# Two-layer encoder step: the mixture-of-experts combine worked by token tile, with the rows of the pairs summed in PSUM and the last layer's output stored from the same block

## What was changed

All eight half-tile groups of pair rows are read into four tile buffers of their own, with every read issued at the start. VectorE adds only the upper four of a token's rows to the lower four. The four rows that are left are each multiplied by the identity on TensorE, as ordinary matmuls that accumulate in PSUM, on top of the shared product of the same token tile, which is computed first. One VectorE pass per tile then adds PSUM times gate to `xT`. In layer 1 the same block turns the finished tiles back, ScalarE copies them out, and two row buffers feed the stores; the separate store block is gone.

```diff
 def combine(g, l):
-        yt, ys = g.sb("yt", [P, 2, 8, D], c), g.sb("ys", [P, 8, 256], c)
+        yt, ys = [g.sb(f"yt{tt}", [P, 2, 4, D], c) for tt in range(4)], g.sb("ys", [P, 8, 256], c)
+        rows = [g.sb(f"rows{b}", [P, D], c) for b in range(2)] if last_layer else None
+        STORES = [0, 1, 4, 2, 3]
...
-                for i in range(1, 5):
-                    t0 = TILES[ORDER[i]][0]
-                    if i >= 3:
-                        sp.wait_ge(t_done, i - 1)
-                    sp.dma_start(yt[:, i % 2], pair_rows[t0:t0 + P]).then_inc(y_in[i % 2], 16)
+                for tt in range(4):
+                    t0 = TILES[tt][0]
+                    for h in range(2):
+                        for a in range(2):
+                            sp.dma_start(yt[tt][:, a, 2 * h:2 * h + 2], pair_half[t0:t0 + P, a, 2 * h:2 * h + 2]
+                                         ).then_inc(y_in[tt][h], 16)
+                if last_layer:
+                    for i, tt in enumerate(STORES):
+                        t0, n = TILES[tt]
+                        sp.wait_ge(copied, 2 * i + 2)
+                        dst = O["y_prompt"][0, t0:t0 + n, :] if tt < 4 else O["y_sample"][0]
+                        sp.dma_start(dst, rows[i % 2][0:n]).then_inc(stored[i % 2], 16)
...
-                            last = pe.transpose(g.ps[:, 2 + i % 2, j * P:j * P + P], yt[:, i % 2, 0, j::KT], g.ident[:])
-                for i in range(4):
-                    shared_down(2 * i)
-                    shared_down(2 * i + 1)
-                    turn(i)
-                turn(4)
+                def shared_down(tt):
+                    t0, n = TILES[tt]
+                    per_bank = 512 // n
+                    for j in range(KT):
+                        for k in range(2):
+                            pe.matmul(space(tt, j), g.w2s[:, k, j::KT], g.hid[:, k, t0:t0 + n],
+                                      start=(j % per_bank == 0 and k == 0), stop=False)
+                def turn(tt):
+                    for h in range(2):
+                        pe.wait_ge(summed, 2 * tt + h + 2)
+                        for b in (2 * h, 2 * h + 1):
+                            for j in range(KT):
+                                last = pe.matmul(space(tt, j), yt[tt][:, 0, b, j::KT], g.ident[:],
+                                                 start=False, stop=(b == 3 and j % 4 == 3))
+                    last.then_inc(t_done, 1)
+                def turn_back(i):
+                    tt = STORES[i]
+                    t0, n = TILES[tt]
+                    pe.wait_ge(res, KT * (ORDER.index(tt) + 1))
+                    if tt == 4:
+                        pe.wait_ge(copied, 2)
+                    for half in range(2):
+                        for j in range(4):
+                            last = pe.transpose(g.ps[0:n, ROOM[tt], half * 512 + j * P:half * 512 + (j + 1) * P],
+                                                g.xT[:, half * 4 + j, t0:t0 + n], g.ident[:])
+                        last.then_inc(turned, 1)
+                shared_down(4)
+                shared_down(0)
+                turn_sample()
+                shared_down(1)
+                shared_down(2)
+                turn(0)
+                pe.wait_ge(res, KT)
+                shared_down(3)
+                turn(1)
+                turn(2)
+                if last_layer:
+                    turn_back(0)
+                turn(3)
+                if last_layer:
+                    for i in range(1, 5):
+                        turn_back(i)
+            if last_layer:
+                @block.scalar
+                def _(act):
+                    for i, tt in enumerate(STORES):
+                        n = TILES[tt][1]
+                        if i >= 2:
+                            act.wait_ge(stored[i % 2], 16 * (i // 2))
+                        for half in range(2):
+                            act.wait_ge(turned, 2 * i + half + 1)
+                            act.activation(rows[i % 2][0:n].rearrange("t (p k) -> t k p", k=KT)[:, half * 4:half * 4 + 4],
+                                           g.ps[0:n, ROOM[tt], half * 512:half * 512 + 512].rearrange(
+                                               "t (k p) -> t k p", k=4), ACT.Copy).then_inc(copied, 1)
...
-                    step(dve.tensor_tensor(y[:, 0:4], y[:, 0:4], y[:, 4:8], ALU.add))
-                    step(dve.tensor_tensor(y[:, 0:2], y[:, 0:2], y[:, 2:4], ALU.add))
-                    dve.tensor_tensor(y[:, 0], y[:, 0], y[:, 1], ALU.add).then_inc(summed, 1)
+                def add_up(tt, h):
+                    dve.wait_ge(y_in[tt][h], 32)
+                    y = yt[tt]
+                    dve.tensor_tensor(y[:, 0, 2 * h:2 * h + 2], y[:, 0, 2 * h:2 * h + 2], y[:, 1, 2 * h:2 * h + 2], ALU.add
+                                      ).then_inc(summed, 1)
...
-                add_up(0)
-                for i in range(5):
-                    if i < 4:
-                        shared(2 * i)
-                        shared(2 * i + 1)
-                        add_up(i + 1)
-                        dve.wait_ge(shared_res, len(PIECES) * (2 * i + 2))
-                    routed(i)
-                    dve.wait_ge(res, KT * (i + 1))
+                sample_rows()
+                for i in range(4):
+                    add_up(i, 0)
+                    take(i)
+                    add_up(i, 1)
+                take(4)
+                dve.wait_ge(res, 5 * KT)
...
-def store(g):
...
         moe(g, 1)
-        store(g)
```

More of the change, by code:

```diff
@@ L1601, in combine, with space @@
 def combine(g, l):
-    nc = g.nc
+    nc, O = g.nc, g.O
     ORDER = [4, 0, 1, 2, 3]
+    SPACE = {4: 3, 0: 0, 1: 1, 2: 2, 3: 3}
+    last_layer = l == 1
     with ExitStack() as c:
-        yt, ys = g.sb("yt", [P, 2, 8, D], c), g.sb("ys", [P, 8, 256], c)
[L1607 to L1610, removed]
+        yt, ys = [g.sb(f"yt{tt}", [P, 2, 4, D], c) for tt in range(4)], g.sb("ys", [P, 8, 256], c)
+        rows = [g.sb(f"rows{b}", [P, D], c) for b in range(2)] if last_layer else None
+        ys_in, summed, shared_in, t_done, res, part = (g.sem(x) for x in (
+            "ys_in", "summed", "shared_in", "t_done", "res", "part"))
+        y_in = [[g.sem(f"y_in{tt}{h}") for h in range(2)] for tt in range(4)]
+        turned, copied = g.sem("turned"), g.sem("copied")
+        stored = [g.sem("stored0"), g.sem("stored1")]
+        def space(tt, j):
+            n = TILES[tt][1]
+            return g.ps[:, SPACE[tt], j * n:(j + 1) * n]
+        STORES = [0, 1, 4, 2, 3]
+        ROOM = {0: 0, 1: 1, 4: 0, 2: 2, 3: 3}
         with nc.Block() as block:
@@ L1614, in _ @@
                 pair_rows = g.y_pairs.rearrange("(j t) d -> t j d", j=8)
+                pair_half = g.y_pairs.rearrange("(a b t) d -> t a b d", a=2, b=4)
                 for q in range(4):
                     sp.dma_start(ys[q * TS:(q + 1) * TS], pair_rows[TP:T, :, q * 256:(q + 1) * 256]).then_inc(ys_in, 16)
-                for i in range(1, 5):
-                    t0 = TILES[ORDER[i]][0]
-                    if i >= 3:
-                        sp.wait_ge(t_done, i - 1)
-                    sp.dma_start(yt[:, i % 2], pair_rows[t0:t0 + P]).then_inc(y_in[i % 2], 16)
+                for tt in range(4):
[4 more added lines that the diff above has]
+                                         ).then_inc(y_in[tt][h], 16)
@@ L1623, in _ @@
+                if last_layer:
[4 more added lines that the diff above has]
+                        sp.dma_start(dst, rows[i % 2][0:n]).then_inc(stored[i % 2], 16)
+                    sp.wait_ge(stored[0], 48)
+                    sp.wait_ge(stored[1], 32)
             @block.tensor
             def _(pe):
[L1625 to L1630, removed]
-                    for j in range(KT):
[L1632 to L1637, removed]
-                            last = pe.transpose(g.ps[:, 2 + i % 2, j * P:j * P + P], yt[:, i % 2, 0, j::KT], g.ident[:])
-                    last.then_inc(t_done, 1)
@@ L1655, in _, with turn_sample @@
-                turn(4)
+                def shared_down(tt):
+                    t0, n = TILES[tt]
+                    per_bank = 512 // n
+                    for j in range(KT):
+                        for k in range(2):
+                            pe.matmul(space(tt, j), g.w2s[:, k, j::KT], g.hid[:, k, t0:t0 + n],
+                                      start=(j % per_bank == 0 and k == 0), stop=False)
+                def turn_sample():
+                    pe.wait_ge(summed, 1)
+                    for j in range(KT):
+                        for q in range(4):
+                            r = slice(q * TS, (q + 1) * TS)
+                            last = pe.matmul(g.ps[r, SPACE[4], j * TS:(j + 1) * TS], ys[r, 0, j::KT], g.ident[r, r],
+                                             start=False, stop=(j == KT - 1))
+                    last.then_inc(t_done, 1)
@@ L1673, in routed, with sample_rows @@
-                def routed(i):
```

(22 more changed lines are left out.)

## The program it belongs to

```python
def moe_tokens(h, rw, rb, w1, w3, w2, s1, s3, s2):
    ...
    routed = moe_dispatch(h, idx, g, w1, w3, w2)      # sum over a token's 8 experts
    shared = (jax.nn.silu(h @ s1) * (h @ s3)) @ s2
    return (routed + shared).astype(h.dtype)
# and the layer adds  gate * moe_tokens(...)  to its input x
```

## Baseline

| what | value |
|---|---|
| time before, median of 3 runs | 2564.4 us (2560.62 to 2568.48) |
| the profiled execution's own time | 2568.13 us |
| its span | 2566.0 us |
| busy, share of the span: TensorE / VectorE / ScalarE | 88% / 30% / 18% |
| granted TensorE clock, mean of the span | 0.923 |
| the combine of layer 0 | starts at 1291.8 us, next stage at 1360.7 us |
| the combine of layer 1 | starts at 2485.1 us, store from 2552.7 us to the end |
| granted clock from 2440 to 2473 us (experts; TensorE busy 28.97 of 33.00 us) | 1.00 |
| granted clock from 2505 to 2515 us (combine; TensorE busy 2.37 of 10.00 us) | 0.54 |
| granted clock from 2515 to 2530 us (combine; TensorE busy 9.70 of 15.00 us) | 0.74 |

### One profiled run, no edit

The page is one execution under the profiler, slowest core; times in us unless marked ns, Lnnn a source line. Parts: engine busy times, 40 slices in busy tenths (PEclk is TensorE's granted clock), DMA queues, the critical chain, the costliest instruction groups (busy, mean ns, idle before and its releaser), DMA issues. The chain is left out here.

```text
span 2566.0 us, 39496 instructions
## 1 busy us (share of the span) xinstructions
PE 2249.9 (88%) x16101; PEld 1197.6 (47%) x16101; DVE 765.3 (30%) x1724; ACT 469.9 (18%) x1026; POOL 216.1 (8%) x265
## 2 busy tenths in 40 slices
PE   5999599987899999999845989889699999999963
PEld 3784255586533333333233776559543333333333
DVE  2452367324211111111165122451511111111118
ACT  2210144312211111111102212100411111111100
POOL 0000000000111111111100000000111111111100
PEclk8999698788999999999967999979899999999986
DMA  7210576312799999999672240030679999999946
GB/s 259 75 65 34 182 263 214 133 66 91 294 409 399 393 412 399 375 414 400 229 278 67 66 47 20 1 99 1 239 301 393 412 402 420 370 398 394 392 173 235
DMA packets 163296, 629.63 MB, mean 245 GB/s; under 512 B 44928, under 2 KB 54944, under 8 KB 113452
## 3 DMA queue, kind: packets, MB, share of 16 engines
q1 hardware_dynamic: 133484, 548.81, 55.7%
q0 software_dynamic: 28384, 76.08, 7.7%
q10 hardware_dynamic: 1248, 2.23, 0.2%
HBM read 593.40 MB, written 62.87 MB: 256 GB/s over the span
## 5 line engine op out<-in xcount | busy, mean ns | idle before, releaser
L1440 PE MATMUL ps<-w,hgT 128*32 128x512 f32 x6016 | 677.7, 603 | 38.3 <-issue 32.0
L1440 PEld LDWEIGHTS ps<-w,hgT 128*32 128x32 f32 x6016 | 193.4, 111 | 451.5 <-issue 436.4
L1456 PE MATMUL ps<-w,hidT 128*32 128x512 f32 x3008 | 342.2, 595 | 2.9 <-DVE y L1570 1.8
L1563 DVE SCALAR_TENSOR_TENSOR hidq<-ps,gate,silu 128x256 f32<-128x256 f32 x94 | 45.4, 483 | 590.9 <-ACT silu L1529 582.3
L1529 ACT ACTIVATE silu<-ps 128x256 f32<-128x256 f32 x92 | 35.3, 384 | 827.8 <-PE ps L1440 827.8
L1456 PEld LDWEIGHTS ps<-w,hidT 128*32 128x32 f32 x3008 | 88.5, 109 | 187.0 <-issue 185.6
L1310 POOL DMA_INDIRECT hg<-h_rows,from_row x92 | 93.4, 1015 | 949.6 <-DVE gate L1558 895.3
L1570 DVE COPY y<-ps 128x512 f32<-128x512 f32 x92 | 63.6, 691 | 338.4 <-PE ps L1456 338.4
L409 PE MATMUL ps<-hT,ring 128*128 128x272 f32 x512 | 122.0, 397 | 18.6 <-PEq L288 18.6
L1847 PE MATMUL ps<-hT,ring 128*128 128x272 f32 x512 | 122.3, 402 | 0.0
L1432 PEld LDWEIGHTS ps<-ident,hg 128*128 128x128 f32 x768 | 82.2, 141 | 82.3 <-issue 82.3
(11 more groups left out here) (360 smaller groups left out, 2349.7 us busy)
## 6 DMA issues: line engine op xcount, KB each, us to landing
w<-in_exp_w_dram SPq DMA_DIRECT2D x384, 1024.0 KB, 14.6
modw<-in_w_mod_dram SPq DMA_DIRECT2D x40, 1024.0 KB, 5.2
yt<-y_pairs SPq DMA_DIRECT2D x8, 4096.0 KB, 15.6
ring<-in_ab_w_in_dram SPq DMA_DIRECT2D x6, 2048.0 KB, 8.8
slab<-in_w_mod_dram SPq DMA_DIRECT2D x4, 2048.0 KB, 21.5
ring<-in_c_w_in_dram SPq DMA_DIRECT2D x4, 2048.0 KB, 11.0
w<-in_ab_w_out_dram SPq DMA_DIRECT2D x1, 4096.0 KB, 12.9
h_rows<-htok SPq DMA_DIRECT2D x8, 512.0 KB, 2.6
```

The source lines that it names most:

```text
L1440: last = pe.matmul(flat(UP)[UNIT * j:UNIT * j + UNIT, :].rearrange("p (a n) -> p a n", a=2), hgT[:, k, UNIT * j:UNIT * j + UNIT], w13[slot ...
L1456: last = pe.matmul(flat(Y[half])[UNIT * j:UNIT * j + UNIT, :], hidT[:, k, UNIT * j:UNIT * j + UNIT], w2[slots[j]][:, k, half * 512:half * ...
```

## Expected

TensorE was taken to bound both combines, at 62 us of stream a layer; layer 0 ending about 2.5 us earlier and layer 1 7.5 us earlier sum to 10 us less: 2554 us, range 2532 to 2582.

## On the chip

Slower: a run takes 2.4% more time than it did.

The changed kernel takes 2623.74 us (median of 4 runs, 2620.25 to 2628.56) against 2562.51 us before: ratio 1.0238, 95% interval 1.0211 to 1.0266. It is 61 us slower; the forecast was 10 us faster.

What follows compares the result with a forecast made beforehand.

Steps and rivals of the forecast that it cites:

- VectorE is relieved to about 31 us a layer: Combine: smaller additions and the shared slices' own passes leave VectorE, whose block took 67 us, leaving about 31 us.
- The reads, all issued at once, take about 44 us and do not set the end: Combine's row reads: 17.8 MB at 409 GB/s need 44 us, last rows landing near 2532 us, before the end.
- TensorE sets the end, with 416 large records a layer: Combine: a tile's turn grows from 8 records to 64, the shared product from 64 wide to 160 narrow; TensorE ends last.
- The stream is dense and runs near full clock after a slow start: TensorE's stream in the combine: dense stretches run near clock 1.00, so full pitch was taken after a slow start.
- At full clock a record takes 0.136 us, so a layer's stream takes 62 us: TensorE's 416 records a layer: 57 us at the experts' pitch of 0.136 us, taken as 62 us with the slow start.
- 0.246 us a record, the pitch of the combine's own transposes, is a price of the lower clock: TensorE's stream in the combine: 1.97 us over 8 transposes; at that pitch a layer's records would take 102 us.
- The counter-case: Clock stays near its lower level through the small matmuls, 0.246 us a record: about 2640 us; slower in all 0.21.
- The store in the block and its row buffers end layer 1 about 11 us after TensorE's stream: Layer 1's end: residual, four tiles turned back and two waiting row buffers add about 11 us, ending near 2558 us.

## Afterwards

### Why the prediction was wrong

The main cause: in both combines TensorE runs plain float32 matmuls whose stationary operands (the ones loaded into the array ahead of each matmul) are every eighth float32 of a row, 32 bytes apart, and each such load holds the array's stream to 0.24 us a record, at full clock too, whether 128 or 32 columns follow. The change raises the large records of a layer from 96 (64 wide ones and 32 transposes) to 416 and so makes 101 us of them, where before VectorE's 67 us set the block. With the same records read contiguously in layer 1, the pitch, the time from one record to the next, fell to 0.114 us and that block from 113.8 to 69.5 us.

Point by point:

- *VectorE is relieved to about 31 us a layer.* Right in kind and size: its busy time fell by 52 us in all, from 765.3 to 713.2, it is 30.2 us in layer 1's combine and store, and in the combines it waits for TensorE.
- *The reads, all issued at once, take about 44 us and do not set the end.* Right: 409 GB/s, over about 47 us after the start.
- *TensorE sets the end, with 416 large records a layer.* Right, to the record.
- *The stream is dense and runs near full clock after a slow start.* Right: the granted clock was 0.50 in the first 7 us and 1.00 from 17 us on.
- *At full clock a record takes 0.136 us, so a layer's stream takes 62 us.* This is the step that failed. The 0.136 us came from the experts' transposes, which are no plain matmuls and whose operand is contiguous (`hg[b][:, k * P:(k + 1) * P]`); the new records are plain matmuls and read `j::KT`. Measured: 0.240 us a record and 101 us a layer, 39 us more than forecast in each of two layers, 78 us in all. The forecast of 10 us less and this make about 68 us more, which is what the trace shows: layer 0's combine grew by 35.9 us, layer 1's combine and store by 32.9.
- *0.246 us a record, the pitch of the combine's own transposes, is a price of the lower clock.* Right for transposes, as the rows below show, but no price for the new matmuls at any clock. The counter-case (2640 us, by a clock that stays low) came near the measured time by luck: its 0.246 us happens to lie near the 0.240 us that strided plain matmuls take at full clock.
- *The store in the block and its row buffers end layer 1 about 11 us after TensorE's stream.* Right: 2614.7 to 2626.8 us, 12.1 us. From the last residual pass to the end it is 9.9 us against 13.9 before, a gain of 4 us.

The kernel before also shows that the step alone does not make the price. Its combine's transposes read the same strided operand (`j::KT`), and they follow the clock: eight of them took 1.97 us at 0.50 and 1.16 us at 1.00. First a timeline row, then two stretches with the granted clock third from the end:

```profile
1330.25 1.16 PE L1638 MATMUL ps<-ident,yt 128*128 128x128 f32 x8 [3.20 <-DVE yt L1671]
```

```profile
1330.20:1331.50 1.30, 1.16 (x8) 0.97 (x8) 1.30 (x6) 0.00 (x0) 0.00 (x0) 1.00 1.03 416
2547.90:2550.00 2.10, 1.97 (x8) 1.57 (x8) 2.04 (x9) 0.00 (x0) 0.00 (x0) 0.50 0.00 0
```

Eight contiguous transposes of the changed kernel took 1.04 us at full clock, so a strided operand costs a transpose little, and a plain matmul with a contiguous operand takes 0.114 us. With 128 columns at full clock only a plain matmul with a strided operand takes 0.24 us. Why transposes are spared, no run shows.

The trace of before held the answer in its weight loads. Of the kernel before, weight loads by line, busy us, mean ns of one:

```profile
L1847 PEld LDWEIGHTS ps<-hT,ring 128*128 128x128 f32 x512 | 99.0, 194 | 22.7 <-issue 1.9
L1432 PEld LDWEIGHTS ps<-ident,hg 128*128 128x128 f32 x768 | 82.2, 141 | 82.3 <-issue 82.3
L904 PEld LDWEIGHTS ps<-hT,w 128*128 128x128 f32 x256 | 62.6, 328 | 1.6 <-issue 0.6
L1647 PEld LDWEIGHTS ps<-hid,w2s 128*128 128x128 f32 x128 | 37.1, 331 | 36.8 <-issue 25.1 <-DVE xT L1688 5.3
```

The first two read their operand contiguously, the last two as every eighth number: 328 and 331 ns against 194 and 141 ns. All are plain matmuls but the second, the experts' transposes. Line 904 is an output projection with 272 columns, in a stretch at clock 0.97 (532 to 600 us), so a low clock does not explain its long load. There the wide stream hides the load: 64.2 us over 256 records is 0.251 us, against 0.239 us (122.3 / 512) for line 1847 with contiguous loads. With the 128 columns of the new records, 0.24 us a record instead of 0.114, nothing hides it.

On the pages: the Trainium skill, Advanced Engine Details and Errata, section SBUF Cachelines, says that SBUF has lines of 16 bytes and that at least two hits on a line are needed to hide the access. For plain matmuls the runs agree: with layer 1's operands read 8 bytes apart, two float32 numbers in a line, a record takes 0.120 us, and 16 bytes apart, one in a line, 0.235 us. The strided transposes above do not show it. The same skill, TensorE: Matmul & The Clock Gate, section LDWEIGHTS, prices a load by its columns alone; its formula gives, as an estimate, 128 / 1.2 = 107 ns here. The contiguous pitch at full clock, 0.11 us, agrees with that; the strided 0.24 us and the contiguous 0.21 us at clock 0.50 do not, and the measurement decides.

That both layers read contiguously would have brought the change below before is an estimate, not a run: 2585.7 us with layer 1 alone, less the 44 us that layer 1's block gained, is about 2541 us. In layer 1 those reads leave a block of 69.5 us, 11 us under before's 80.9, where the forecast was 7.5 us under; but they put the features in another order, so that a kernel with the right order has still to pay for it somewhere.

### What to carry to other kernels

Before moving sums or transposes onto TensorE, look at how the stationary operand lies in SBUF: a price per record can only be taken from a row whose operand has the same step and whose matmul is of the same kind, plain or transpose, and the weight loads' own rows show it (328 ns strided, 194 contiguous, in plain matmuls of the kernel before). A strided load that a 272-column stream hid (0.251 us a record) came into the open when the same kind of work was cut into 128-column and 32-column matmuls (0.24 us a record for both), so count loads, not columns. If the features must be interleaved, let the step leave two float32 numbers in each 16 bytes, or reorder them once where an engine writes them anyway (not tried here).

### What the runs showed of the hardware

- The price of a strided load in plain float32 matmuls is a step: per record, 0.114 us contiguous, 0.120 us at 8 bytes, 0.235 us at 16 bytes, 0.24 us at 32 bytes, with 128 loaded columns.
- Float32 transposes were spared it: eight with their operand 32 bytes apart took 1.16 us at clock 1.00 and 1.97 us at 0.50.
- The stream of strided plain matmuls hardly depends on the clock (0.23 us a record at 0.50 and at 1.00), the contiguous one does (0.21 and 0.11 us). A clock that rises is thus no sign that the stream will speed up.
- The changed blocks repeat closely: layer 0's, with the same code in the traces of the changed kernel and of the two runs that changed only layer 1's reads, took 104.7, 104.7 and 104.8 us, while whole runs of one kernel spread over some 20 us.
